# The sorting stages of each pair of heads spread over 19 rows instead of 13, and the next tile's tables eight rows later

## Chip, cores and metric

The kernel runs on one core of a Trainium2 chip. The metric is the device time of one execution in microseconds (us). Inputs are float32. Engines are named as in the profile: PE is TensorE, DVE VectorE, ACT ScalarE, POOL GpSimd, SP SyncE.

## What is computed

Two encoder layers over 528 rows (16 meta tokens and 512 tokens) of width 1024. Each layer has a mixer (layer 0 attention and a short convolution, layer 1 a causal pooling with a small matrix product) and then a product-key expert layer, cut here to what matters:

```
def peer_ffn(x, norm_g, w_query, sub_keys, expert_u, expert_v):
    h = rms_norm(x, norm_g)
    q = (h @ w_query).reshape(t, 8, 2, 128)
    s = einsum('thpc,phkc->thpk', q, keys)           # 128 scores per head and half
    sv, si = top_k(s, 16)
    cand = sv[:, :, 0, :, None] + sv[:, :, 1, None, :]   # 16 x 16 sums per head
    top_s, top_pos = top_k(cand, 16)
    idx = ...                                        # 8 heads x 16 experts per token
    gate = softmax(top_s)
    act = gelu(einsum('tnd,td->tn', expert_u[idx], h))
    return einsum('tn,tnd->td', gate * act, expert_v[idx])
```

So every token needs 128 experts, and of each expert a row of u and a row of v, 4 KB each.

## The kernel before

**Rows.** The expert work goes token by token. A "row" below is one token's 128 experts: one indirect DMA (POOL, L1384) gathers 128 pairs of u and v, 1 MB, into a ring of six groups in the on-chip memory. DVE multiplies the u half with the token's activations that ScalarE laid out, and sums (L1511, "the dot"). After four rows (a quad) DVE and ACT form GELU and gate (L1473 to L1493 on DVE, L1458 on ACT), ACT turns each row's 128 weights into a diagonal matrix w_col (L1464), and PE adds the weighted v half to the output sum (L1404, two calls and four profile records per row). Layer 0 and layer 1 follow each other as eight tiles of 128 rows, tile 0 to tile 7, behind one chunk of 16 meta rows; 1040 rows in all.

**What lets a row start.** gather_pool lets the gather of row r go when the dot of row r-6 has been done (s_dot) and the sum of row r-12 (s_acc), since a group of the ring has room for u of one row and v of two. ScalarE can be eight rows ahead of PE (W_SLOTS).

**The order around a row.** Everything else is hung behind rows by hand, as hooks (at, step): behind row `at` of the tile the engine does the step, before it goes to its next row. While tile j runs, the routing of the next tile is made this way: job j+2 (job 0 is the meta rows, job 1 tile 0, and so on). Four pieces (pairs of heads) have their queries multiplied on PE at rows QUERIED = 7, 27, 47, 67 and the seven rows ahead of each; 15 rows after each of these (SORT) DVE starts topk_stages, thirteen stages with one stage per row: the first two read scores in PSUM, the tenth (split_places, L1180 to L1186), eleventh (look_up, L1194) and twelfth (add_up, L1199, L1200) find places, and the last (number, L1204) writes the expert numbers and raises s_routed. After the fourth piece come logits_vector (L1254), the exponential on ACT (tail_scalar, L1283), gates_vector (L1261 to L1265) and tables_vector (L1277, L1278), which writes the index table from which the next tile gathers.

**The start of a later tile.** start_stages_* prepares the tile after that, from row 88 on. In tiles 2 to 5 it holds the pooling mixer: pool_norm_vector on DVE behind row 96 writes hb (L1308), pool_diff_tensor on PE behind rows 92 to 95 (four matmuls each, L1332, L1333), pool_scalar on ACT behind row 99 (L1349, L1351), pool_mix_tensor on PE behind rows 100 to 103 (L1341), pool_vector behind row 111. The first pool_diff_tensor waits for five things, two of which matter here:

```
pe.wait_ge(s_hf, k + 1)                          # hb written by pool_norm_vector
pe.wait_ge(s_routed, first_piece(job) + 1)       # number() of the fourth piece
```

Tile 1 has start_tensor behind row 98 (which waits for norm_vector behind DVE's row 104) in place of the pooling, tile 6 neither, tile 7 no routing. Tile 0 has its own table (FIRST_QUERIED) with a denser order.

Of the kernel before, what the change touches and what calls it, by code (L numbers as in the profile page):

```python
# [12 lines left out]
P = 128  # L13
# [96 lines left out]
def program(nc, x, x_T, meta_tokens, mixer_small, even_w_in, even_w_out, odd_norm_g, odd_pool_w, odd_pool_scale, ffn_norm_g, peer_w_query,  # L110
# [3 lines left out]
    with ctx:  # L114
# [1098 lines left out]
        TOPK_STAGES = 13  # L1213
# [67 lines left out]
        def tail_scalar(act, job, n, heads=HEADS):  # L1281
            act.wait_ge(s_exp_in, counted(job))
            nc.scalar.activation(soft[0:n, 0:TOPK * heads], soft[0:n, 0:TOPK * heads], ACT.Exp).then_inc(s_exp, 1)  # L1283
# [284 lines left out]
                          (at + TURN_TOOK, lambda p=p: queryT_scalar(act, p, P))]  # L1568
            return hooks

        def routing_vector(dve, job, queried=QUERIED, first=0, done=None):
            hooks = []
            for n, at in enumerate(queried):
                s = first + n
                stages = topk_stages(dve, first_piece(job) + s, s, P)
                hooks += [(at + SORT + i, stages[i]) for i in range(TOPK_STAGES)]
                if done is not None:
                    hooks += [(at + SORT + TOPK_STAGES, lambda s=s: done(dve, s))]
            return hooks
# [69 lines left out]
        @block.scalar  # L1649
        def _(act):  # L1650
            mixer_scalar(act)
            act.wait_ge(s_mproj, 4)
            for c in range(4):
                nc.scalar.copy(META_ROWS[:, 256 * c:256 * c + 256], psum[32 * c:32 * c + META, 0, 0:256]).then_inc(s_mmix, 1)
            act.wait_ge(s_mmix, 4)
            norm_scalar(act, 0, META, META_ROWS)
            transposed_scalar(act, 0, META)
            keep_scalar(act, 0, None)
            act.wait_ge(s_mix, 2)
            norm_scalar(act, 1, P, tile_of(0))  # L1660
            meta_scalar(act)
            transposed_scalar(act, 1, P)
            keep_scalar(act, 1, None)

            def first_query(s):
                query_scalar(act, first_piece(1) + s, P, QUERY_BANK)
                queryT_scalar(act, first_piece(1) + s, P)
            first_query(0)
            tail_scalar(act, 0, P, 2)
            act.wait_ge(s_idx, 1)  # L1670
            stage_u(act, 0, 0)
            take_projected(act, 4)
            take_projected(act, 5)
            take_projected(act, 6)
            first_query(1)
            act.wait_ge(s_piece, 1)
            stage_u(act, 1, 1)
            piece_exponentials(act, 0)
            for i in range(7, 2 * TILES):
                take_projected(act, i)  # L1680

            def tile(j, hooks, more=True):
                take_scalar(act, j - 1 if j else None)
                for c in range(TILE_CHUNKS):
                    stage = []
                    if more or c < TILE_CHUNKS - 1:
                        def next_indices(c=c):
                            if c == TILE_CHUNKS - 1:
                                act.wait_ge(s_idx, j + 2)
                            if isinstance(j, int) and j == 0 and c % 2 and c < TILE_CHUNKS - 1:  # L1690
                                act.wait_ge(s_piece, (c + 1) // 2 + 1)
                            stage_u(act, number(j, c) + 1, c % 2)
                        stage = [(0, next_indices)]
                    columns_scalar(act, j, c, ident, stage + of_chunk(hooks, c))

            def kept(j):
                return [(1, lambda: keep_scalar(act, j + 2, CHUNK + TILE_ROWS * j))]

            def iteration(j, start=()):
                tile(j, kept(j) + routing_scalar(act, j + 2) + [(94, lambda: tail_scalar(act, j + 2, P))] + list(start))  # L1700

            act.wait_ge(s_setup, SETUP_STEPS)
            early = routing_scalar(act, 1, META_QUERIED, 2)
            columns_scalar(act, None, 0, fold, of_chunk(early, 0) + [(12, lambda: piece_exponentials(act, 1))])
            tile(0, [(at - CHUNK, f) for at, f in early if at >= CHUNK] +
                 [(15, lambda: norm_scalar(act, 2, P, tile_of(1))),
                  (19, lambda: piece_exponentials(act, 2)), (20, lambda: pool_norm_scalar(act, 0, 3, META, META_ROWS)),
                  (22, lambda: transposed_scalar(act, 2, P)), (23, lambda: keep_scalar(act, 2, CHUNK)),
                  (33, lambda: piece_exponentials(act, 3))] +
                 routing_scalar(act, 2, FIRST_QUERIED) + [(104, lambda: tail_scalar(act, 2, P))] +  # L1710
                 start_stages_scalar(act, 3, None, tile_of(2), FIRST_START))
            iteration(1, start_stages_scalar(act, 4, None, tile_of(3)))
            iteration(2, start_stages_scalar(act, 5, 1, tile_of(0)))
            for j in range(3, LAST - 1):
                iteration(j, start_stages_scalar(act, j + 3, j - 1, tile_of(j - 2)))
            iteration(LAST - 1)
            tile(LAST, (), more=False)
            take_scalar(act, LAST)

        @block.vector  # L1720
        def _(dve):
            mixer_vector(dve)
            dve.wait_ge(s_iota, 1)

            nc.vector.memset(tv[:, :, :], 0.0).then_inc(s_routed, 1)
            dve.wait_ge(s_routed, 1)

            dve.wait_ge(s_mmix, 4)
            norm_vector(dve, 0, META, META_ROWS, 0)
            add_projected(dve, 2)  # L1730
            add_projected(dve, 3)
            norm_vector(dve, 1, P, tile_of(0), 0)
            for stage in topk_stages(dve, 0, 0, P, meta=True):
                stage()
            logits_vector(dve, 0, P, 2)
            meta_indices_vector(dve)
            gates_vector(dve, 0, P, 2)
            stages = topk_stages(dve, first_piece(1), 0, P)
            for i, stage in enumerate(stages):
                if i == 4:  # L1740
                    meta_gates_vector(dve)
                if i == TOPK_STAGES - 1:
                    dve.wait_ge(s_gateT, 1)
                stage()
            piece_indices(dve, 0)

            def tile(j, hooks):
                for c in range(TILE_CHUNKS):
                    dots_vector(dve, j, c, rows_for((j + 1) % 2), of_chunk(hooks, c))

            def iteration(j, layer, start=()):
                dve.wait_ge(s_hd, j + 2)
                tile(j, routing_vector(dve, j + 2) + tables_hooks(dve, j + 2, layer, 96) + list(start))

            dve.wait_ge(s_meta_rows, 1)
            stages = topk_stages(dve, first_piece(1) + 1, 1, P)
            dots_vector(dve, None, 0, meta_rows.rearrange("p a b -> p (a b)"),
                        [(1 + i, stages[i]) for i in range(TOPK_STAGES)] +
                        [(14, lambda: piece_indices(dve, 1)), (15, lambda: piece_gates(dve, 0))])
            dve.wait_ge(s_hd, 2)  # L1760
            early = routing_vector(dve, 1, META_QUERIED, 2, piece_indices)
            tile(0, [(at - CHUNK, f) for at, f in early] +
                 [(4, lambda: piece_gates(dve, 1)), (21, lambda: norm_vector(dve, 2, P, tile_of(1), 0)),
                  (26, lambda: piece_gates(dve, 2)), (37, lambda: pool_norm_vector(dve, 0, META, META_ROWS)),
                  (40, lambda: piece_gates(dve, 3))] +
                 routing_vector(dve, 2, FIRST_QUERIED) + tables_hooks(dve, 2, 0, 107) +
                 start_stages_vector(dve, 3, None, tile_of(2), FIRST_START) + [(122, lambda: fold_gain_vector(dve))])
            iteration(1, 0, start_stages_vector(dve, 4, None, tile_of(3)))
            iteration(2, 0, start_stages_vector(dve, 5, 1, tile_of(0)))
            for j in range(3, LAST - 1):  # L1770
                iteration(j, 1, start_stages_vector(dve, j + 3, j - 1, tile_of(j - 2)))
            iteration(LAST - 1, 1)
            dve.wait_ge(s_hd, LAST + 2)
            tile(LAST, ())
            gelu_weights(dve, number(LAST, TILE_CHUNKS - 1), QUADS * number(LAST, TILE_CHUNKS) - 1, TILE_CHUNKS % 2, QUADS - 1)
# [85 lines left out]
```

## Time and profile before

| what | us |
|---|---|
| median of three runs | 3090.79 (3089.8 to 3094.43) |
| span of the profiled execution | 3088.0 |
| PE busy | 2642.4 (86%) |
| DVE busy | 2092.2 (68%) |
| ACT, POOL busy | 580.4, 998.7 |
| gathers (software DMA queue) | 1090.59 MB |

The span runs from the first to the last instruction of one execution; for that execution no other time is given, and the three timed runs lie 1.8 to 6.4 us above its span. Busy times overlap one another and say by themselves nothing of what bounds the kernel.

### The profile page before, as it was taken

What the parts mean: (1) busy time and instruction counts of PE and PEld (TensorE: products, weight loads), DVE (VectorE), ACT (ScalarE), POOL (GpSimd) and SP (SyncE); (2) the same over time, 40 slices, a digit from 0 to 9 for tenths busy, and PEclk for the clock granted to TensorE, in tenths of its full rate; (3) what the DMA queues carried; (4) which work ended last, traced back from release to release, by engine and by line L of the source; (5) the groups of instructions that cost most, each with busy time, mean ns of one, the idle gap of its engine ahead of it and who ended that gap; (6) DMA issues with size and microseconds to landing.
All of it is one profiled execution on the core that took longest, in us unless ns stands there. A gap on an engine that the chain in (4) does not pass through costs nothing.

```text
span 3088.0 us, 27335 instructions
## 1 busy us (share of the span) xinstructions
PE 2642.4 (86%) x6960; PEld 1224.5 (40%) x6960; DVE 2092.2 (68%) x6388; ACT 580.4 (19%) x1765; POOL 998.7 (32%) x1107
## 2 busy tenths in 40 slices
PE   8999889897898788868888898888888889877777
PEld 4675434343343333333333434343343334333333
DVE  2133469788688658766788668875877688755555
ACT  1125112111111111112111111121112111111111
POOL 0000033333333333323333333333333333333332
PEclk9999999999999999989999999999999999899999
DMA  3231279999999999999999999999999999999997
GB/s 138 82 128 57 82 294 401 400 389 415 421 421 420 406 421 415 412 420 414 408 415 411 416 416 413 407 412 415 411 416 413 417 410 410 417 421 419 416 416 315
DMA packets 164789, 1137.05 MB, mean 368 GB/s; under 512 B 18560, under 2 KB 19584, under 8 KB 29216
## 3 DMA queue, kind: packets, MB, share of 16 engines
q0 software_dynamic: 149760, 1090.59, 86.1%
q1 hardware_dynamic: 14880, 44.78, 3.9%
q8 instruction: 57, 0.93, 0.1%
q14 instruction: 92, 0.75, 0.1%
HBM read 1133.13 MB, written 2.10 MB: 368 GB/s over the span
## 4 chain that ended last, share of the span: by engine, by line
DMA 50%; PE 30%; DVE 12%; issue 6%; ACT 1%; POOL 1%; POOLq 0%; DVEq 0%
DMA ring_early<-in_peer_vu,idx_u 15%; DMA ring_early<-in_peer_uv,idx_u 15%; PE psum L1404 14%; DMA ring_late<-in_peer_uv,idx_u 12%; DMA ring_late<-in_peer_vu,idx_u 8%; PE psum L1022 4%; DVE ring_early L1511 4%; PE psum L675 3%; PE psum L579 3%; DVE ring_late L1511 2%; PE psum L717 2%; PE psum L611 1%; DVE work L1139 1%; DVE si L1137 1%; PE psum L643 1%
## 5 line engine op out<-in xcount | busy, mean ns | idle before, releaser
L1404 PE MATMUL psum<-ring_early,w_col 128*128 128x512 f32 x2784 | 1349.8, 628 | 262.5 <-ACT w_col L1464 253.9
L1511 DVE SCALAR_TENSOR_TENSOR ring_early<-ring_early,psum 128x1024 f32<-128x1024 f32 x696 | 847.2, 1218 | 434.8 <-DMA ring_early<-in_peer_uv,idx_u 221.2
L1404 PEld LDWEIGHTS psum<-ring_early,w_col 128*128 128x128 f32 x2784 | 546.4, 201 | 981.0 <-issue 852.3
L1404 PE MATMUL psum<-ring_late,w_col 128*128 128x512 f32 x1376 | 669.6, 625 | 116.8 <-ACT w_col L1464 103.9
L1511 DVE SCALAR_TENSOR_TENSOR ring_late<-ring_late,psum 128x1024 f32<-128x1024 f32 x344 | 418.9, 1218 | 209.3 <-DMA ring_late<-in_peer_uv,idx_u 136.9
L1384 POOL DMA_INDIRECT ring_early<-in_peer_vu,idx_u x348 | 329.3, 946 | 619.8 <-DVE ring_early L1511 302.2
L1384 POOL DMA_INDIRECT ring_early<-in_peer_uv,idx_u x348 | 328.1, 943 | 582.9 <-DVE ring_early L1511 323.8
L1464 ACT ACTIVATE w_col<-ident,weight 128x128 f32<-128x128 f32 x1024 | 343.3, 392 | 634.9 <-DVE weight L1493 632.7
L1404 PEld LDWEIGHTS psum<-ring_late,w_col 128*128 128x128 f32 x1376 | 269.6, 200 | 468.5 <-issue 406.4
L1458 ACT ACTIVATE ge<-ga 128x4 f32<-128x4 f32 x260 | 53.4, 205 | 1383.6 <-DVE ga L1479 1383.4
L1022 PE MATMUL psum<-wq,hbT 128*128 128x512 f32 x512 | 270.7, 616 | 24.8 <-DVE work L1139 23.7
L1384 POOL DMA_INDIRECT ring_late<-in_peer_uv,idx_u x172 | 162.3, 944 | 285.3 <-DVE ring_late L1511 168.4
L1384 POOL DMA_INDIRECT ring_late<-in_peer_vu,idx_u x172 | 161.8, 941 | 258.5 <-PE psum L1404 137.8
L1022 PEld LDWEIGHTS psum<-wq,hbT 128*128 128x128 f32 x512 | 101.9, 200 | 157.8 <-issue 129.4
L486 POOL IOTA iota<- 128x16 f32 x1 | 0.1, 145 | 298.4 <-ACT catT L806 298.4
L579 PE MATMUL psum<-w_ring,hT 128*128 128x512 f32 x192 | 84.7, 602 | 5.7 <-DVE hT L856 5.7
L675 PE MATMUL psum<-hT,w_ring 128*128 128x264 f32 x384 | 86.2, 387 | 1.3 <-ACT qkv L753 1.3
L675 PEld LDWEIGHTS psum<-hT,w_ring 128*128 128x128 f32 x384 | 72.7, 190 | 14.7 <-ACT qkv L753 1.6
L579 PEld LDWEIGHTS psum<-w_ring,hT 128*128 128x128 f32 x192 | 36.9, 194 | 51.9 <-issue 50.9
L1511 DVE DVE_READ_ACCUMULATOR ring_early<-ring_early,psum 128x1 f32 x696 | 57.3, 82 | 0.0
L1487 DVE TENSOR_SCALAR ge<-ge 128x4 f32<-128x4 f32 x260 | 43.5, 167 | 20.0 <-ACT ge L1458 20.0
L717 PE MATMUL psum<-w_ring,catT 128*128 128x512 f32 x128 | 56.8, 599 | 0.0
(227 smaller groups left out, 1704.5 us busy)
## 6 DMA issues: line engine op xcount, KB each, us to landing
wq<-in_peer_w_query SPq DMA_DIRECT2D x16, 1024.0 KB, 19.0
w_ring<-in_even_w_in SPq DMA_DIRECT2D x6, 2048.0 KB, 8.1
ring_early<-in_peer_vu,idx_u POOLq DMA_INDIRECT x348, 12.9
ring_early<-in_peer_uv,idx_u POOLq DMA_INDIRECT x348, 12.9
w_ring<-in_even_w_out SPq DMA_DIRECT2D x1, 4096.0 KB, 13.8
ring_late<-in_peer_vu,idx_u POOLq DMA_INDIRECT x172, 12.9
ring_late<-in_peer_uv,idx_u POOLq DMA_INDIRECT x172, 12.9
hT<-in_x_T SPq DMA_DIRECT2D x4, 528.0 KB, 5.1
```

The costliest lines, as they stand in the source:

```text
L579: last = nc.tensor.matmul(psum[0:n, 4 + i % 4, :], hT[:, k, block_of(t)], w_ring[:, g % 2, k, :], start=(k == 0), stop=(k == KD - 1))
L611: return nc.tensor.matmul(dst, lhsT, rhs, start=False, stop=True, skip_group_check=True)
L643: last = nc.tensor.matmul(psum[0:DH, 4 * par, out_cols(b)], vs[par][0:rows, b, :], z_cols(wts, b)[0:rows, :], start=(b == 3), stop=True, s ...
L675: last = nc.tensor.matmul(psum[:, 4 + 2 * (i % 2) + half, 0:HALF], w, hT[:, k, HALF * half:HALF * half + HALF], start=(k == 0), stop=(k == ...
L717: last = nc.tensor.matmul(dst, catT[:, k, cols_of(t)], w_out_sb[:, k, c], start=(i < 4 and k == 0), stop=(k == KD - 1))
L1022: ins = nc.tensor.matmul(dst[0:n, :], hbT[:, k, 0:n], wq[:, k, bass.ts(s, 512)], start=(k == 0), stop=(k == KD - 1))
L1384: nc.gpsimd.indirect_dma_start(pair_cells(at), None, uv_rows if at.side else vu_rows, bass.IndirectOffsetOnAxis(idx_u[par][:, i:i + 1], 0) ...
L1404: ins = nc.tensor.matmul(y_ps[:, half, :], w_col[:, i % W_SLOTS, :], v_cell(at)[:, 512 * half:512 * half + 512], start=False, stop=stop, s ...
L1458: nc.scalar.activation(ge[:, :], ga[:, :], ACT.Exp, scale=-GELU_B).then_inc(s_gexp, 1)
L1464: nc.scalar.activation(w_col[:, i % W_SLOTS, :], base[:, :], ACT.Copy, scale=weight[par][:, i:i + 1]).then_inc(s_wcol, 1)
L1487: c.did(nc.vector.tensor_scalar(ge[:, :], ge[:, :], 1.0, None, ALU.add))
L1511: nc.vector.scalar_tensor_tensor(out=cell, in0=cell, scalar=1.0, in1=rows, op0=ALU.mult, op1=ALU.mult, accum_out=dot[par][:, i:i + 1]).the ...
```

## The change

The routing of iterations 1 to 6 (jobs 3 to 8) uses `paced`: stage i of a piece stands behind row at + SORT + i + i//2, so the offsets 0, 1, 2, ... 12 become 0, 1, 3, 4, 6, 7, 9, 10, 12, 13, 15, 16, 18. For the fourth piece (at = 67) the last four stages move from rows 91, 92, 93, 94 to rows 95, 97, 98, 100. The tables of the next tile start behind row 104 instead of 96, the exponential on ACT behind 102 instead of 94. Nothing is added or removed. Tile 0 and the meta rows keep `in_turn`.

```
+        def paced(i):
+
+            return i + i // 2
+
+        def in_turn(i):
+
+            return i
+
-        def routing_vector(dve, job, queried=QUERIED, first=0, done=None):
+        def routing_vector(dve, job, queried=QUERIED, first=0, done=None, pace=in_turn):
...
-                hooks += [(at + SORT + i, stages[i]) for i in range(TOPK_STAGES)]
+                hooks += [(at + SORT + pace(i), stages[i]) for i in range(TOPK_STAGES)]
...
-                tile(j, kept(j) + routing_scalar(act, j + 2) + [(94, lambda: tail_scalar(act, j + 2, P))] + list(start))
+                tile(j, kept(j) + routing_scalar(act, j + 2) + [(102, lambda: tail_scalar(act, j + 2, P))] + list(start))
...
-                tile(j, routing_vector(dve, j + 2) + tables_hooks(dve, j + 2, layer, 96) + list(start))
+                tile(j, routing_vector(dve, j + 2, pace=paced) + tables_hooks(dve, j + 2, layer, 104) + list(start))
```

On DVE, at row 94 of tile 4 (the dot of row 94 is the first line), the end of the fourth piece stood like this before; the five newton lines and L1308 (hb) follow the last line:

```order
L1511 SCALAR_TENSOR_TENSOR ring_early,dot<-ring_early,psum 128x1024
L1204 SCALAR_TENSOR_TENSOR top_i<-ia,ib 128x32
L1511 SCALAR_TENSOR_TENSOR ring_early,dot<-ring_early,psum 128x1024
L1473 TENSOR_TENSOR ga<-dot 128x4
L1475 SCALAR_TENSOR_TENSOR ga<-ga,dot 128x4
L1479 TENSOR_SCALAR ga<-ga 128x4
L1511 SCALAR_TENSOR_TENSOR ring_early,dot<-ring_early,psum 128x1024
L1485 TENSOR_TENSOR gx<-dot,gateT 128x4
L1487 TENSOR_SCALAR ge<-ge 128x4
L1489 RECIPROCAL ge<-ge 128x4
L1493 TENSOR_TENSOR weight<-gx,ge 128x4
L1254 TENSOR_TENSOR soft<-top_s 128x128
```

In the changed kernel L1308 stands behind row 96 as before, and then, from the second half of row 98 (add_up) to row 100:

```order
L1200 TENSOR_REDUCE ib<-work 128x32
L1511 SCALAR_TENSOR_TENSOR ring_late,dot<-ring_late,psum 128x1024
L1473 TENSOR_TENSOR ga<-dot 128x4
L1475 SCALAR_TENSOR_TENSOR ga<-ga,dot 128x4
L1479 TENSOR_SCALAR ga<-ga 128x4
L1511 SCALAR_TENSOR_TENSOR ring_early,dot<-ring_early,psum 128x1024
L1485 TENSOR_TENSOR gx<-dot,gateT 128x4
L1487 TENSOR_SCALAR ge<-ge 128x4
L1489 RECIPROCAL ge<-ge 128x4
L1493 TENSOR_TENSOR weight<-gx,ge 128x4
L1204 SCALAR_TENSOR_TENSOR top_i<-ia,ib 128x32
```

L1204, which raises s_routed, moved from behind row 94 (two dots ahead of hb) to behind row 100 (four dots behind hb).

PE's order is the same in both kernels. This is row 92 of tile 2, with what each instruction waits for (two_heads_routed is s_routed, pool_input_ready is s_hf):

```order
L1404 MATMUL psum<-ring_early,w_col 128x512 [waits weight_column_ready,rows_landed0]
L1404 MATMUL psum<-ring_early,w_col 128x512
L1332 MATMUL psum<-band,hb 128x128 [waits late_constants_step,pool_weights_scaled,two_heads_routed,meta_rows_placed,pool_input_ready]
L1333 MATMUL psum<-band_prev,prev 128x128
L1332 MATMUL psum<-band,hb 128x128
```

Nothing moved here, but one of the five things waited for comes from a later place of DVE.

On ACT, the exponential of the gates (L1283) moves from a place ahead of pool_scalar (L1351 is its last copy) to one behind it:

```order
 L1351 COPY prev<-hb 128x1024
 L1458 ACTIVATE ge<-ga 128x4
-L1464 ACTIVATE w_col<-ident,weight 128x128 x4
+L1464 ACTIVATE w_col<-ident,weight 128x128 x3
+L1283 ACTIVATE soft<-soft 128x128
+L1464 ACTIVATE w_col<-ident,weight 128x128
 L1458 ACTIVATE ge<-ga 128x4
 L1464 ACTIVATE w_col<-ident,weight 128x128 x4
```

## Rows read from the trace of the kernel before

**Rows 1.** The page: the chain of work that ended last, by engine.

```profile
DMA 50%; PE 30%; DVE 12%; issue 6%; ACT 1%; POOL 1%; POOLq 0%; DVEq 0%
```

**Rows 2.** Windows, tile 4: busy of PE, PEld, DVE, ACT, POOL; clock, DMA share, GB/s.

```profile
1776.00:2102.00 326.00, 284.20 (x689) 128.07 (x687) 246.99 (x762) 60.93 (x193) 120.59 (x129) 0.95 1.01 413
```

**Rows 3.** The page: DMA issues, the last figure being us from issue to landing.

```profile
ring_early<-in_peer_uv,idx_u POOLq DMA_INDIRECT x348, 12.9
```

**Rows 4.** Timeline, DVE: first dots of tiles 4, 5 and 7, last dot of all.

```profile
1775.52 1.22 DVE L1511 SCALAR_TENSOR_TENSOR ring_early<-ring_early,psum 128x1024 f32<-128x1024 f32 x1 [0.73 <-DMA ring_early<-in_peer_vu,idx_u]
...
2101.30 1.22 DVE L1511 SCALAR_TENSOR_TENSOR ring_late<-ring_late,psum 128x1024 f32<-128x1024 f32 x1 [0.72 <-DMA ring_late<-in_peer_vu,idx_u]
...
2753.12 1.22 DVE L1511 SCALAR_TENSOR_TENSOR ring_early<-ring_early,psum 128x1024 f32<-128x1024 f32 x1 [0.72 <-DMA ring_early<-in_peer_vu,idx_u]
...
3073.95 1.22 DVE L1511 SCALAR_TENSOR_TENSOR ring_early<-ring_early,psum 128x1024 f32<-128x1024 f32 x1 [1.24 <-DMA ring_early<-in_peer_uv,idx_u]
```

**Rows 5.** Timeline, DVE, tile 4: rows 91 to 97, then the dots of rows 105, 106.

```profile
2007.13 1.22 DVE L1511 SCALAR_TENSOR_TENSOR ring_early<-ring_early,psum 128x1024 f32<-128x1024 f32 x1 [0.34 <-DMA ring_early<-in_peer_uv,idx_u]
...
2008.86 0.17 DVE L1180 COPY top_s<-tv 128x32 f32<-128x32 f32 x1
...
2010.59 1.21 DVE L1511 SCALAR_TENSOR_TENSOR ring_late<-ring_late,psum 128x1024 f32<-128x1024 f32 x1
...
2012.29 0.76 DVE L1194 TENSOR_TENSOR cand<-cand,sif 128x256 f32<-128x256 f32 x2
...
2013.64 1.22 DVE L1511 SCALAR_TENSOR_TENSOR ring_late<-ring_late,psum 128x1024 f32<-128x1024 f32 x1
...
2015.97 1.21 DVE L1511 SCALAR_TENSOR_TENSOR ring_early<-ring_early,psum 128x1024 f32<-128x1024 f32 x1
...
2017.11 0.19 DVE L1204 SCALAR_TENSOR_TENSOR top_i<-ia,ib 128x32 f32<-128x32 f32 x1
...
2021.71 0.15 DVE L373 TENSOR_SCALAR newton_a<-ss 128x1 f32<-128x1 f32 x1
...
2023.31 1.22 DVE L1511 SCALAR_TENSOR_TENSOR ring_early<-ring_early,psum 128x1024 f32<-128x1024 f32 x1
...
2043.11 1.22 DVE L1511 SCALAR_TENSOR_TENSOR ring_late<-ring_late,psum 128x1024 f32<-128x1024 f32 x1 [0.70 <-DMA ring_late<-in_peer_vu,idx_u]
...
2045.60 1.22 DVE L1511 SCALAR_TENSOR_TENSOR ring_early<-ring_early,psum 128x1024 f32<-128x1024 f32 x1 [1.25 <-DMA ring_early<-in_peer_vu,idx_u]
```

**Rows 6.** What made PE wait ahead of L1332: us in total, times.

```profile
  DVE hb L1308: 1.0, 4
```

**Rows 7.** Timeline, PE, tile 4: differences of row 92, sums of rows 93, 94.

```profile
2023.96 0.38 PE L1332 MATMUL psum<-band,hb 128*128 128x128 f32 x2
...
2024.85 1.88 PE L1404 MATMUL psum<-ring_late,w_col 128*128 128x512 f32 x4
...
2027.46 1.88 PE L1404 MATMUL psum<-ring_early,w_col 128*128 128x512 f32 x4
```

**Rows 8.** Timeline, PE: sixteen sums behind a gap (tile 4), sixteen without (tile 1).

```profile
2012.95 8.74 PE L1404 MATMUL psum<-ring_early,w_col 128*128 128x512 f32 x16 [3.80 <-ACT w_col L1464]
...
1047.75 7.03 PE L1404 MATMUL psum<-ring_early,w_col 128*128 128x512 f32 x16
```

**Rows 9.** Windows behind that gap, columns as in rows 2.

```profile
2013.00:2016.00 3.00, 3.00 (x4) 1.43 (x5) 3.00 (x8) 2.22 (x7) 1.28 (x2) 0.50 1.01 418
```

**Rows 10.** Timelines, PE and POOL: end of the sum of row 103 and the gather of row 115.

```profile
2054.22 1.03 PE L1341 MATMUL psum<-pool_w,hbT 128*128 128x256 f32 x4
...
2055.15 0.94 POOL L1384 DMA_INDIRECT ring_early<-in_peer_uv,idx_u  x1 [1.62 <-PE psum L1404]
```

**Rows 11.** Timelines, tile 0, row 14: its gather behind an empty queue, and its dot.

```profile
473.10 0.94 POOL L1384 DMA_INDIRECT ring_early<-in_peer_uv,idx_u  x1 [1.93 <-PE psum L1404]
...
478.56 1.22 DVE L1511 SCALAR_TENSOR_TENSOR ring_early<-ring_early,psum 128x1024 f32<-128x1024 f32 x1 [0.27 <-DMA ring_early<-in_peer_uv,idx_u]
```

## The prediction

> **What bounds the kernel now.** I read the chain that ended last first, then the windows of the tiles, then DVE's, POOL's and PE's timelines around the sorting. Half of the chain is DMA [rows 1], and in tile 4 the DMA engines are busy without a break (share 1.01) at 413 GB/s, while PE is busy 284 of 326 us and DVE 247 [rows 2]. The busy shares don't say whether DVE's bursts cost anything. The distance between a row's gather and its dot does. It is 12.9 us in the median [rows 3], and a gather that finds the queue empty needs only 473.10 to 478.56 = 5.46 us until its dot starts [rows 11]. So in the middle of a tile every gather waits some 7 us behind others. The data of a row come every 2.49 us (2043.11 to 2045.60), and DVE stands idle 0.70 to 1.25 us until they land [rows 5].
>
> How much could a smoother DVE give? Tile 4 takes 2101.30 - 1775.52 = 325.8 us for 128 rows, tile 7, which has no sorting, (3073.95 - 2753.12) = 320.8 us for 127 rows [rows 4]. At 2.49 us per row these would be 318.7 and 316.2: 7.1 and 4.6 us of late landings. The difference, 2.5 us, is the most that all routing and pooling cost a tile, so six tiles hold 15 us at the very most. Within a sorting burst the path shows no break. The dot of row 91 still waited for its data, at 2007.13; that of row 94 started at 2015.97, 8.84 us later, where three steps make 7.47: DVE is 1.4 us behind. Two rows later it is in step again, with hb's stage still to come (2021.71) [rows 5]. A lag of 1.4 us out of a reserve of 7 us delays nothing. So I price the gain of the spreading at 0; if the reserve were not there it would be that lag, 1.4 us for each of 24 bursts.
>
> **The change part by part.**
>
> *Stages moved.* They are the same instructions, so DVE's busy time stays. The new place of the fourth piece meets pool_norm_vector. Counted from DVE's rows, with 2.49 us per row as the step: a dot alone costs 1.14 us (2015.97 to 2017.11), with the GELU argument 1.73 (2007.13 to 2008.86), with the weights 1.70 (2010.59 to 2012.29), split_places 1.73 (2008.86 to 2010.59), look_up 1.35 (2012.29 to 2013.64), add_up 2.33 - 1.14 = 1.19 (2013.64 to 2015.97), pool_norm_vector 1.60 (2021.71 to 2023.31) [rows 5]. Now row 95 takes 1.73 + 1.73 = 3.46 (0.97 behind), row 96 1.70 + 1.60 = 3.30 (1.78 behind), row 97 1.14 + 1.35 = 2.49 (1.78), row 98 2.33 (1.62), row 99 1.73 (0.86). Row 100's dot starts 0.9 us late, and behind its dot and weights (1.70) comes number, 0.2 us. With c the time at which row 100's data land, s_routed is raised at c + 0.9 + 1.9 = c + 2.8. DVE's own lag again stays below the reserve.
>
> *The wait that this adds.* In tiles 2 to 5, PE waits behind row 92 for s_routed and for hb. Until now hb came last and PE waited 1.0 us for it in four times together [rows 6]; its first difference started at 2023.96 [rows 7]. The row 100 of that tile is due five steps ahead of the dot of row 105, at 2043.11 - 12.45 = 2030.7 [rows 5], so the release moves to 2033.5, 9.5 us later. Nothing else is on PE's list that it could do: all sums from row 93 on are queued behind. Three things follow.
> First, the clock. PE will have stood idle for about 8 us. Behind an idle stretch of 3.80 us the granted clock was 0.50, the 1.2 GHz level, for the next 3 us [rows 9], and sixteen sums took 8.74 us in place of 7.03, 1.7 us more [rows 8]. I add 1.7.
> Second, the gathers. A difference and a row's sum take 2.61 us (2024.85 to 2027.46) [rows 7]; 0.93 us after a sum POOL starts the gather that waited for it (2054.22 to 2055.15) [rows 10]. The gather of row 105 needs the sum of row 93: c + 2.8 + 2.61 + 1.7 + 0.93 = c + 8.0. Its dot is due at c + 12.45, so 4.4 us remain where 5.46 are needed [rows 11]: 1.0 us lost. The next three gathers come every 2.61 us against a step of 2.49, which makes 1.4 us. From row 109 on no difference stands between the sums and PE is faster than the DMA.
> Third, ACT. pool_scalar, behind row 99, waits for the last difference, at about c + 13, and DVE's weights behind row 104 need the exponential that ACT does after it. This holds DVE some 2 to 3 us, but at a time when the dots of rows 105 to 108 are late anyway and the gathers hang on PE; I price it at 0 behind the 1.4. If it were not covered it would add those 2 to 3 us.
>
> Sum: 4 tiles x 1.4 = 5.7 us. Late landings that any tile has (some 7 us in tile 4, in steps) give PE time where one falls between rows 96 and 105; I take 0.7 off the sum for that. Bounds of one place: nothing, if the clock stays at the upper level and the wait is a little shorter (5.46 against 4.4 + 1.7), and 3.5 to 4 us, if the slow clock lasts twice as long and the hold of DVE is not covered.
>
> *Tables and exponential later.* logits, gates and tables go from rows 96, 99, 100 to 104, 107, 108. The next tile's first indices are staged behind row 112, which ACT reaches when DVE is at row 116, eight rows after the table. They cost 0, since DVE idles 0.70 to 1.25 us in each such row [rows 5]. Were the table late, the next tile's first gathers would be late by the same time. Tiles 1 and 6 have no pooling: in tile 1 start_tensor waits for DVE's row 104 before and after, and in tile 6 nothing waits. Tile 0 is unchanged. No SP transfer is moved: the layer 1 loads hang on queries of tile 2, whose rows stay.
>
> The time: the profiled execution spans 3088.0 us, the median of the runs is 2.8 us more. 3090.8 + 5.0 = 3096 us.
>
> One rule bears on the price of an empty queue. The Trainium skill, "DMA: Bandwidth & Descriptors", section "Anatomy of one DMA - SWDGE (gpsimd) path", fits a transfer's time as about 2.0 us and its bytes at 436 GB/s; for 1 MB that is an estimate of 4.4 us, against 5.46 from issue to dot in this trace. By the page 4.4 us would just do and each place would cost next to nothing at first, some 0.4 us by row 108; the row decides here. "TensorE: Matmul & The Clock Gate", section "HAM oscillation - how this bites in real kernels", in the same skill, says that a kernel whose PE waits for data falls back to the slow clock at every wait; by that rule, and by the trace, the 8 us wait is paid a second time when it ends.
>
> **The rivals.**
> *The reserve holds* (0.27): PE's wait is there, yet the gathers still come in time. Then the time is 3090 to 3092. For it speaks that the margin missed is only 1.0 to 1.4 us out of 12.9 and that with the upper clock there would be 0.7 us to spare; against it, that a wait of half this length already brought the lower clock [rows 8, 9].
> *The queue runs dry by 1 to 2 us per place* (my forecast, 0.48): 3093 to 3099, likeliest 3096.
> *PE, ACT and DVE wait in a ring* (0.18): the same wait, but pool_scalar's hold of ACT, the late weights of row 104 and the slow clock add to the late gathers. At 3.5 to 5 us per place the time is 3105 to 3111. It decides as soon as the dot of row 105 waits for DVE and not for its data.
> *DVE's bursts did cost* (0.07): part of the 2.5 us per tile comes back; at half of it in six tiles, 7 us less, less PE's wait; 3084 to 3088. Against it speaks the reserve of 7 us. It is the rival on the other side, and it decides where the distance from gather to dot in a burst falls under 5.5 us, which the trace shows in tile 0 only, and tile 0 is left alone.
>
> **How the numbers follow.** 0.2% (6.2 us) is about what a measurement tells from no change. Of my forecast's 0.48 about a quarter lies over 3097, which with the ring gives slower 0.32. The reserve holding, and the rest of the forecast, give the same 0.62. Faster takes most of the last case, 0.06. The range reaches from 3088 (reserve held, and a little gained) to 3105 (the ring's lower end); the likeliest case alone has 3093 to 3099.
>
> **What would show it.** In the changed profile, L1332 has a wait on DVE's L1204 four times, of 7 to 9 us each, and PE's clock is at the lower level behind it. The gathers of rows 105 to 108 in tiles 2 to 5 start 4 to 5 us ahead of their dots and not 12.9, and the DMA share of those 10 us falls below 1. Tiles 1 and 6 keep their length. The tables' wait shows nowhere. I am wrong if DVE isn't late at row 100, or if a tile without pooling changes by over 1 us.

## The result

| | median us | runs | ratio to before, 95% interval |
|---|---|---|---|
| before | 3090.76 (3086.58 to 3095.16) | 16 | |
| changed | 3096.39 (3093.92 to 3100.07) | 16 | 1.0017 (1.001 to 1.0023) |

The changed kernel is 5.6 us slower, 0.17%, and the interval excludes no change. The forecast was 3096 us. The profiled execution of the changed kernel took 3095.89 us, 1.7 more than its span of 3094.2.

**The profile after.** First the line of the page that answers to [rows 1]: DMA's share of the chain falls from 50% to 46% and PE's rises from 30% to 37%.

```profile
DMA 46%; PE 37%; DVE 9%; issue 6%; POOL 1%; ACT 1%; POOLq 0%; DVEq 0%
```

Next what made PE wait ahead of L1332, the answer to [rows 6]: in place of 1.0 us for hb, 30.9 us for the last sorting stage, four times.

```profile
  DVE top_i L1204: 30.9, 4
```

Then tile 4 around row 100. DVE's timeline shows, in this order, the dot of row 95, which still waits for its data, the last stage, the dot of row 104, DVE's hold ahead of that row's weights, and the dots of rows 105, 106, 108 and 109:

```profile
2018.01 1.22 DVE L1511 SCALAR_TENSOR_TENSOR ring_early<-ring_early,psum 128x1024 f32<-128x1024 f32 x1 [0.46 <-DMA ring_early<-in_peer_vu,idx_u]
...
2033.10 0.18 DVE L1204 SCALAR_TENSOR_TENSOR top_i<-ia,ib 128x32 f32<-128x32 f32 x1
...
2041.46 1.22 DVE L1511 SCALAR_TENSOR_TENSOR ring_late<-ring_late,psum 128x1024 f32<-128x1024 f32 x1 [0.60 <-DMA ring_late<-in_peer_vu,idx_u]
...
2047.09 0.17 DVE L1487 TENSOR_SCALAR ge<-ge 128x4 f32<-128x4 f32 x1 [4.32 <-ACT ge L1458]
...
2047.79 1.21 DVE L1511 SCALAR_TENSOR_TENSOR ring_late<-ring_late,psum 128x1024 f32<-128x1024 f32 x1
...
2048.93 1.22 DVE L1511 SCALAR_TENSOR_TENSOR ring_early<-ring_early,psum 128x1024 f32<-128x1024 f32 x1
...
2053.22 1.22 DVE L1511 SCALAR_TENSOR_TENSOR ring_early<-ring_early,psum 128x1024 f32<-128x1024 f32 x1 [0.35 <-DMA ring_early<-in_peer_vu,idx_u]
...
2057.30 1.22 DVE L1511 SCALAR_TENSOR_TENSOR ring_early<-ring_early,psum 128x1024 f32<-128x1024 f32 x1 [1.90 <-DMA ring_early<-in_peer_vu,idx_u]
```

PE's timeline there, the answer to [rows 7]: the first difference of row 92 behind a wait of 7.65 us, the sums of rows 93 and 94.

```profile
2033.43 0.77 PE L1332 MATMUL psum<-band,hb 128*128 128x128 f32 x2 [7.65 <-DVE top_i L1204]
...
2035.28 3.51 PE L1404 MATMUL psum<-ring_late,w_col 128*128 128x512 f32 x4
...
2039.51 1.88 PE L1404 MATMUL psum<-ring_early,w_col 128*128 128x512 f32 x4
```

POOL's timeline: the gathers of rows 104, 105, 108 and 109 (106 and 107 lie between them at the same distance of 2.61 us).

```profile
2029.37 0.94 POOL L1384 DMA_INDIRECT ring_late<-in_peer_vu,idx_u  x1 [1.46 <-DVE ring_late L1511]
2039.55 0.94 POOL L1384 DMA_INDIRECT ring_late<-in_peer_vu,idx_u  x1 [9.24 <-PE psum L1404]
...
2047.38 0.94 POOL L1384 DMA_INDIRECT ring_early<-in_peer_vu,idx_u  x1 [1.67 <-PE psum L1404]
2049.10 0.94 POOL L1384 DMA_INDIRECT ring_early<-in_peer_vu,idx_u  x1 [0.78 <-DVE ring_late L1511]
```

ACT's timeline, the copies of pool_scalar behind row 99:

```profile
2044.93 1.07 ACT L1349 COPY hbT<-psum 128x512 f32<-128x512 f32 x2 [10.33 <-PE psum L1333]
```

And windows (columns as in [rows 2]) over the same stretch:

```profile
2031.00:2036.00 5.00, 2.56 (x9) 2.21 (x10) 3.83 (x13) 1.59 (x6) 0.00 (x0) 0.50 0.92 338
2036.00:2039.00 3.00, 3.00 (x8) 1.39 (x7) 0.78 (x2) 0.00 (x0) 0.00 (x0) 0.58 0.13 44
2039.00:2042.00 3.00, 3.00 (x18) 2.04 (x17) 2.26 (x6) 0.00 (x0) 0.94 (x1) 1.00 0.34 66
2042.00:2045.00 3.00, 3.00 (x16) 1.97 (x15) 0.77 (x3) 0.07 (x1) 1.17 (x2) 1.00 0.96 377
```

The kernel before, in the window that holds the same rows, kept its DMA engines busy without a break:

```profile
2036.00:2039.00 3.00, 3.00 (x8) 1.33 (x7) 1.75 (x3) 0.00 (x0) 1.07 (x2) 1.00 1.00 418
```

Read together: PE stands until DVE's L1204. For 9.24 us POOL waits for PE and lets no gather go. From 2036 to 2042 the DMA engines move 44 and 66 GB/s. The gather of row 108 is then 2053.22 - 2047.38 = 5.84 us ahead of its dot, where the median before was 12.9 [rows 3] and the least in rows 11 was 5.46.

### The profile page after: what moved, and what is told of

The parts are those of the page before. It is cut to its first block, busy times and chain, and to the rows that moved or that the text cites. A ratio compares the mean times of both kernels' runs of the same rounds, so it can differ in the third digit from the quotient of the medians.

```text
span 3094.2 us, 27335 instructions
## 1 busy us (share of the span) xinstructions
PE 2637.4 (85%) x6960; PEld 1225.5 (40%) x6960; DVE 2094.9 (68%) x6388; ACT 579.8 (19%) x1765; POOL 1001.9 (32%) x1107
## 4 chain that ended last, share of the span: by engine, by line
DMA 46%; PE 37%; DVE 9%; issue 6%; POOL 1%; ACT 1%; POOLq 0%; DVEq 0%
PE psum L1404 19%; DMA ring_early<-in_peer_uv,idx_u 17%; DMA ring_early<-in_peer_vu,idx_u 16%; DMA ring_late<-in_peer_uv,idx_u 9%; PE psum L1022 5%; DMA ring_late<-in_peer_vu,idx_u 4%; DVE ring_early L1511 3%; PE psum L675 3%; PE psum L579 3%; PE psum L717 2%; PE psum L611 1%; DVE ring_late L1511 1%; DVE work L1139 1%; DVE si L1137 1%; PE psum L643 1%
```

## The experiments

The theory: PE's in-order wait for the last stage, made longer by the clock behind it, lets the gathers run dry at four places. A "place" is the stretch around rows 92 to 112 of one of the tiles 2 to 5, the ones with the pooling. Rivals: the spreading or the later tables cost by themselves; the ring over ACT and DVE carries the loss; DVE's bursts matter. All times are medians; each kernel was timed against the kernel before on its chip.

| kernel | us | before there | ratio, 95% interval |
|---|---|---|---|
| fourth piece in turn | 3090.91 | 3091.28 | 1.0 (0.9991 to 1.0009) |
| wait for the read | 3092.88 | 3091.28 | 1.0005 (0.9996 to 1.0014) |
| tables only | 3091.11 | 3091.28 | 1.0003 (0.9994 to 1.0012) |
| last stage at 100 | 3091.89 | 3090.56 | 1.0004 (0.9995 to 1.0013) |
| last stage at 102 | 3113.55 | 3091.28 | 1.007 (1.0056 to 1.0083) |
| filled wait | 3090.36 | 3090.56 | 0.9997 (0.9988 to 1.0006) |
| start later | 3089.73 | 3090.56 | 0.9997 (0.9988 to 1.0006) |
| copies behind row 100 | 3096.28 | 3090.56 | 1.0018 (1.0009 to 1.0027) |
| two stages per row | 3115.87 | 3090.8 | 1.0085 (1.0072 to 1.0099) |
| four stages per row | 3200.25 | 3090.8 | 1.0355 (1.0339 to 1.0371) |

### Is it the fourth piece?

```
+                step = in_turn if n == 3 else pace
-                hooks += [(at + SORT + pace(i), stages[i]) for i in range(TOPK_STAGES)]
+                hooks += [(at + SORT + step(i), stages[i]) for i in range(TOPK_STAGES)]
```

> The changed kernel, but the fourth piece of each tile keeps its thirteen rows in a row (number behind row 94); the first three stay spread and the tables stay late. If PE's wait for the fourth piece's last stage is the whole cost, the time is that of the kernel before, 3091 us within 2, and no gather of rows 105 to 108 starts under 10 us ahead of its dot. If spreading the stages or the later tables cost something by themselves, about three quarters of the 5.6 us or more stay: 3095.

3090.91 us, ratio 1.0. The last stage was no longer what L1332 waited for:

```profile
  DVE hb L1308: 0.7, 3
```

Eighteen of the 24 pieces stay spread and the tables stay late; the loss is gone, and in tiles 2 to 5 every gather of rows 105 to 108 stands 12.9 us or more ahead of its dot. So neither of these costs a measurable time.

### Is it the wait alone?

```
-                pe.wait_ge(s_routed, first_piece(job) + 1)
+                pe.wait_ge(s_read, first_piece(job))
```

The differences go to PSUM banks that the sorting has finished reading after its second stage, so s_read is enough.

> The changed kernel with every stage where it is, but the first pool_diff_tensor waits for the scores of the fourth piece to have been read (s_read, behind row 83) in place of its last stage (s_routed, behind row 100). By the theory of PE's wait 3091 us within 2: L1332 waits for hb again, under 0.5 us each. If the lag of VectorE around row 96 or ScalarE's hold were the cost, the time stays at 3096.

3092.88 us, ratio 1.0005 (0.9996 to 1.0014), with DVE's order exactly that of the changed kernel: no change from before that could be told, though the interval is wide enough to reach into the lowest part of the changed kernel's. The trace is clearer than the time. PE's wait for hb was again 0.7 us in three times, and the gathers of rows 105 to 108 in tiles 2 to 5 stand 11.2 us or more ahead of their dots, where in the changed kernel they have 5.4 to 8.3.

### Do the tables cost?

The kernel before, with 94 and 96 made 102 and 104.

> The kernel before with only the tables and the exponential eight rows later. By the prediction's step on the tables: 3091 us within 2, no wait on them anywhere. The rival, that the late exponential holds ScalarE or the next tile's first gathers, would show as first dots of a tile up to some us late and 3093 or more.

3091.11 us, 0.2 under before, interval 0.9994 to 1.0012. They don't.

### One stage, two doses

```
+                at_stage = [i for i in range(TOPK_STAGES)]
+                if n == 3 and queried is QUERIED:
+                    at_stage[12] = 18     # 20 in the other kernel
-                hooks += [(at + SORT + i, stages[i]) for i in range(TOPK_STAGES)]
+                hooks += [(at + SORT + at_stage[i], stages[i]) for i in range(TOPK_STAGES)]
```

on the kernel before, with the tables of the change.

> The kernel before, with only the last stage of the fourth piece moved from row 94 to row 100 and the tables to 104. VectorE isn't late at row 100 here, so PE is released at c + 1.9 and not at c + 2.8. By PE's wait each place loses 1.4 - 0.9 = 0.5 us: 3093 us, between before and changed. If the time is that of the changed kernel, the 0.9 us of VectorE's lag don't matter and the working has a wrong term; if it is that of before, the floor of 5.5 us is not reached.

> The kernel before, with only the last stage of the fourth piece moved from row 94 to 102 (and the tables to 104, which must follow it). Every other stage keeps its place. PE is released about 3.5 us later than in the changed kernel. By PE's wait each of four places loses 1.4 + 3.5 = 4.9 us: 3091 + 20 = 3111 us, within 3. If spreading is the cost, nothing is spread here and the time is 3091.

At row 100: 3091.89 us, 1.3 over before, with an interval of -1.5 to +4.0 us that holds 0, the 2 us expected, and the lower end of the changed kernel's 3.1 to 7.1. So this run doesn't settle DVE's 0.9 us. PE waited 32.6 us in four times, a little longer than in the changed kernel. The last stage ended at c + 1.8 in tiles 4 and 5, as expected, but at c + 2.8 in tiles 2 and 3, where the data of rows 99 and 100 came 0.9 us late; so two of the four places had the changed kernel's release after all. And at the places themselves the loss is not 0.5 us each: from the dot of row 96 to that of row 112 the four tiles took 43.9, 45.9, 45.4 and 44.0 us against 42.6, 42.6, 42.5 and 42.6 before, 8.9 us together, most of which came back elsewhere (last section). At row 102: 3113.55 us, 22.3 over (expected 20), and PE's wait was

```profile
  DVE top_i L1204: 48.9, 4
```

4 us more per place than at row 100, and the time is (22.3 - 1.3) / 4 = 5.2 us more per place. So one stage of 0.2 us, moved eight rows with nothing spread, makes the whole effect and more. Up to row 100 the reserve and what is given back take most of it.

### Is the clock part of it?

```
+                pe.wait_ge(s_poolw, 1)
+                pe.wait_ge(s_read, first_piece(job))
+                for f in range(8):
+                    nc.tensor.matmul(FA, ident[:, :], pool_w[:, f % 4, :, :].rearrange("p c n -> p (c n)"), start=True, stop=True)
                 pe.wait_ge(s_hf, k + 1)
```

on the changed kernel.

> The changed kernel with eight useless matmuls of 128x512 in front of the wait behind row 92, into the bank that the differences then overwrite: about 7 us of work inside a wait of 7.7, so that PE isn't idle. The stages are all in their places. If the lower clock behind the wait costs the 1.7 us that I put in, the gathers of rows 105 to 108 come 1.7 us earlier, 4 places lose nearly nothing, and the time is 3091 to 3092 although PE does more. If the clock is no part of it, 3096 or, if the filling overruns the wait, more.

3090.36 us: ratio 0.9997 to before, while the changed kernel has 1.0017. PE's timeline in tile 4 shows the filling, the difference, the sum of row 93 and the second difference:

```profile
2023.18 7.03 PE L1328 MATMUL psum<-pool_w,ident 128*128 128x512 f32 x16
2031.00 0.46 PE L1336 MATMUL psum<-band,hb 128*128 128x128 f32 x2 [0.79 <-DVE top_i L1204]
...
2031.96 1.88 PE L1408 MATMUL psum<-ring_late,w_col 128*128 128x512 f32 x4
2033.68 0.38 PE L1336 MATMUL psum<-band,hb 128*128 128x128 f32 x2
```

From the release to the second difference it is 2.68 us; in the changed kernel it was 2038.62 - 2033.43 = 5.19. The granted clock of the stretch was 1.00:

```profile
2025.00:2034.00 9.00, 8.21 (x28) 4.07 (x27) 7.93 (x19) 1.59 (x6) 1.41 (x2) 1.00 0.86 358
```

In tiles 3 to 5 the wait ends at the same stage as without the filling; only the clock behind it differs. In the median, useless work bought the 5.6 us back. But the queue still ran thin, and the places still lost something. This is tile 4: a window behind the release, and the hold of DVE ahead of row 105:

```profile
2034.00:2037.00 3.00, 3.00 (x18) 2.04 (x17) 0.79 (x3) 0.00 (x0) 0.94 (x1) 1.00 0.33 82
```

```profile
2042.15 0.17 DVE L1491 TENSOR_SCALAR ge<-ge 128x4 f32<-128x4 f32 x1 [1.94 <-ACT ge L1462]
```

From the dot of row 96 to that of row 112 the four places took 2.0, 0.5, 0.5 and 1.1 us more than in the kernel that waits for the read, which has the same order on DVE: 4.1 us together, where the changed kernel lost 10 (worked out below, under the loss per place). In tile 2 the filling took 8.34 us and overran the wait: the differences started at c + 5.1, against c + 3.0 in the other tiles. In tiles 3 to 5 the gather of row 105 left at c + 6.6, 5.85 us ahead of the dot's due time; the dot came late because DVE waited for ACT, not because its data were missing. So the filling saved 6 of the 10 us at the places, and the remaining 4 don't show in the time because as much comes back elsewhere (last section). The filled wait with ACT's copies behind row 100 was not run.

### The whole start four rows later

```
-            iteration(2, start_stages_tensor(pe, 5, 1))
+            iteration(2, start_stages_tensor(pe, 5, 1, 92))
```

and the same `at` of 92 for tiles 3 to 5 and for ACT and DVE, on the changed kernel.

> The changed kernel with the whole start of a later tile (pool_norm, differences, copies, mix, pool_vector, norms, transposes) four rows later on all engines in tiles 2 to 5: differences behind rows 96 to 99, hb behind row 100. PE comes to row 96 when VectorE is at row 100, so the wait for the last stage shrinks to under 2.5 us. By PE's wait: 3091 within 2. If the end of the tile then gets too tight (start_tensor behind row 118, copies behind 122), the first gathers of the next tile are late and it is more.

3089.73 us, ratio 0.9997; PE waited 1.0 us in four times, for hb and no longer for the last stage. This keeps the spreading and gives back its loss, but is no faster than before.

### Does the ring over ACT and DVE carry the loss?

```
-                    (at + 11, lambda: pool_scalar(act, k))
+                    (at + 12, lambda: pool_scalar(act, k))
```

on the changed kernel.

> The changed kernel with ScalarE's pool_scalar behind row 100 and not 99, so that the exponential that VectorE needs at row 104 is done before ScalarE waits for PE's differences. PE's wait for the last stage stays 7.7 us. If the ring over ScalarE and VectorE adds to the loss, the time falls, by up to 2 us per place, to 3088 to 3092, and the step from the dot of row 104 to that of 105 falls from 6.3 us to about 2.5. If that hold is covered by the late gathers, as I priced it, the time stays at 3096 within 2 while the step gets shorter.

3096.28 us, the changed kernel's time. DVE's timeline in tile 4, the dots of rows 104, 105 and 106:

```profile
2040.21 1.22 DVE L1511 SCALAR_TENSOR_TENSOR ring_late<-ring_late,psum 128x1024 f32<-128x1024 f32 x1 [0.65 <-DMA ring_late<-in_peer_vu,idx_u]
...
2043.93 1.22 DVE L1511 SCALAR_TENSOR_TENSOR ring_late<-ring_late,psum 128x1024 f32<-128x1024 f32 x1 [1.73 <-DMA ring_late<-in_peer_vu,idx_u]
...
2046.97 1.22 DVE L1511 SCALAR_TENSOR_TENSOR ring_early<-ring_early,psum 128x1024 f32<-128x1024 f32 x1 [1.82 <-DMA ring_early<-in_peer_vu,idx_u]
```

The 4.32 us hold is gone, the step from row 104 to 105 fell from 6.33 to 3.72 us (2.5 was expected), and DVE waits for DMA in its place. The hold was covered by the late gathers, as priced. This run also shows what a gather needs behind a queue that had really run dry: that of row 105 left at 2038.55, 5.38 us ahead of its dot.

### Do bursts cost, and how large is the reserve?

```
+                per = 2 if queried is QUERIED else 1     # 4 in the other kernel
-                hooks += [(at + SORT + i, stages[i]) for i in range(TOPK_STAGES)]
+                hooks += [(at + SORT + i // per, stages[i]) for i in range(TOPK_STAGES)]
```

on the kernel before.

> The kernel before, with two sorting stages behind each row in tiles 1 to 6: a piece's thirteen stages in 7 rows and not 13, the contrary of the change; tables as before. From the rows of before the stages sum to about 13.1 us per piece, and seven rows leave VectorE some 7.4 us beside the dots, so it gets about 5.7 us behind in each of 24 bursts. By the step that a lag inside the reserve of 7.4 us (12.9 - 5.5) costs nothing: 3091 to 3093 us. If bursts cost their lag: 3091 + 24 x 4 us, 3190.

> The same with four stages behind each row: a piece in four rows, VectorE about 13.1 - 4.2 = 8.9 us behind in each burst, over the reserve of 7.4 us. By the reserve each burst loses about 1.5 us, some more where PE's queries come on top: 3091 + 36 to 80 us. If the reserve is larger than I think, 3091; if every us of lag costs, over 3250.

3115.87 us (+25) and 3200.25 us (+109). Both expectations miss: 0 to 2 and 36 to 80. (The first one's price for bursts that cost their lag, 24 x 4 us, doesn't fit its own lag either: 24 x 5.7 would be 137 us.) The size of the lag was wrong, as DVE's timeline of a burst in tile 4 shows. Two per row, the dots of rows 22, 27 and 28:

```profile
1841.72 1.22 DVE L1511 SCALAR_TENSOR_TENSOR ring_early<-ring_early,psum 128x1024 f32<-128x1024 f32 x1 [1.25 <-DMA ring_early<-in_peer_vu,idx_u]
...
1860.47 1.21 DVE L1511 SCALAR_TENSOR_TENSOR ring_late<-ring_late,psum 128x1024 f32<-128x1024 f32 x1
...
1864.86 1.21 DVE L1511 SCALAR_TENSOR_TENSOR ring_early<-ring_early,psum 128x1024 f32<-128x1024 f32 x1
```

Four per row, rows 22 and 25:

```profile
1883.69 1.22 DVE L1511 SCALAR_TENSOR_TENSOR ring_early<-ring_early,psum 128x1024 f32<-128x1024 f32 x1 [1.25 <-DMA ring_early<-in_peer_vu,idx_u]
...
1903.25 1.21 DVE L1511 SCALAR_TENSOR_TENSOR ring_early<-ring_early,psum 128x1024 f32<-128x1024 f32 x1
```

The lags are 1864.86 - 1841.72 - 6 x 2.49 = 8.2 us (I had 5.7) and 19.56 - 7.47 = 12.1 us (I had 8.9). Less the reserve of 7.4 us that is 0.8 and 4.7 us per burst, times 24: 19 and 112 us, against 25 and 109 measured. Taken the other way, the lags less the measured losses per burst (25 / 24 = 1.0 and 109 / 24 = 4.6 us) give a reserve of 7.2 and 7.5 us. So the reserve from the two distances (12.9 less 5.5) is confirmed from the other side, and a burst of 1.4 us, as the kernel before has it, lies far inside it. Why the lags themselves were longer than counted was not worked out.

## Why the prediction was right

*The bound and the gain of 0.* Right. The row taken for the empty queue [rows 11] was not quite one, since the gather of row 13 had left 2.95 us earlier (470.15); the 5.38 us of the kernel with the copies behind row 100, behind a queue that was dry, bears the 5.46 out. With the fourth piece in turn and the others spread, tiles 1 to 6 took, first dot to first dot, 325.6, 349.7, 325.5, 326.3, 325.7 and 326.6 us; before it was 324.4, 349.9, 325.3, 325.8, 325.4 and 326.4. That profiled execution took 3095.58 us, 4.7 over the kernel's median; its tile 1 starts 4.0 us later than before's, so most of that lies ahead of the tiles compared here. None of the three kernels with spreading and without the long wait (fourth piece in turn, wait for the read, start later) is faster than before.

*DVE's time at row 100.* Right to 0.1 us. In tile 4 the dot of row 95 had its data at 2018.01, so c, the time at which row 100's data are due, is five steps later, 2030.46; L1204 ended at 2033.28, c + 2.8.

*The clock.* Right in kind, too small in size. I added 1.7 us from the sixteen sums behind a gap of 3.80 us; in tile 4 a difference and a sum took 5.19 us in place of 2.61, 2.6 us more, and the gather of row 105 started at c + 9.1, not c + 8.0. In tiles 2, 3 and 5 they took 4.12, 5.00 and 4.91 us.

*The loss per place.* From the dot of row 96 to that of row 112, tiles 2 to 5 took 43.2, 44.0, 45.1 and 44.5 us. The kernel that waits for the read has the same order on DVE and no wait; there they took 41.7, 41.6, 41.8 and 41.7. That is 1.5, 2.4, 3.3 and 2.8 us per place, 10 us together and not 5.7. The place that lost least, tile 2, is the one whose slow clock was shortest (4.12 us). That the total still came out at 5.6 is because a part is given back elsewhere, which I had not foreseen (last section); the 0.7 us that I took off for late landings is far from covering it. So the mechanism was right, but the number was right partly by luck, by two errors of opposite sign: each place lost nearly twice what I had, and some 4 us came back.

*ACT's hold.* It was 4.3 us, not 2 to 3, and cost nothing in the changed kernel, as the one with the copies behind row 100 shows. In the filled wait, where the gathers leave earlier, it is what the dot of row 105 waits for: covered here doesn't mean free.

*The tables.* Nothing, as said.

*The rivals.* With the clock at the upper level the data of row 105 would have come in time, as the margin of 0.7 us said: in the filled wait 0.4 us were left (12.45 - 6.6 - 5.46), and the time was that of the kernel before. The ring did form, and by the sign that I had set for it (the dot of row 105 waits for DVE and not for its data) it would have been the ring's case; that sign was badly chosen, since without the hold the dot waited for its data instead and the time stayed. The estimate of 4.4 us from the Trainium skill's fit ("DMA: Bandwidth & Descriptors", section "Anatomy of one DMA - SWDGE (gpsimd) path") did not bear out for issue to dot: 5.84 us behind its gather, the dot of row 108 had still waited 0.35 us for data. What the Trainium skill says of a PE that waits for data ("TensorE: Matmul & The Clock Gate", section "HAM oscillation - how this bites in real kernels"), that it falls back to the slow clock, agrees with the trace, where the granted clock was 0.50 behind 7.65 us of idling.

*The signs.* The four waits, the lower clock behind them and the thin DMA share came as said. The distances didn't: the gathers of rows 105 to 108 in tile 4 stood 8.2, 6.8, 5.5 and 5.8 us ahead of their dots, not 4 to 5; with 5.46 us needed from gather to dot, as the prediction itself had it, they could hardly be less, and what comes late is the dot. And a tile without pooling did change by over 1 us, which I had named as a sign of being wrong: tile 6 went from 326.4 to 325.1 us. It got shorter, and that is part of the time given back. The chances of "slower" add up to 0.30 (0.12 + 0.18), not 0.32.

## What to carry to other kernels

Where rows are taken in order, it isn't enough that an engine has room for a stage at a later row, if another engine waits for that stage: look at what waits for its semaphore, and at which row that waiter stands. The reserve is the distance from issue to use less the least such distance; a delay inside it is free, and what goes over it is lost at every place again, though here some of it came back later. A wait for more than is needed (the last sorting stage, where the end of reading would do) costs nothing until something moves, and then hides the reason.

## What was not expected of the hardware

The DMA engines are not in step. In the changed kernel's tile 4, their share fell to 0.13 and 0.34 between 2036 and 2042, which is 3 x 0.87 + 3 x 0.66 = 4.6 us of lost moving, yet the dot of row 104, whose gather was issued at 2029.37 and was the last one out, still had to wait for its data until 2041.46. So most of the engines had finished it by 2036, some 5 us ahead of the last one (an inference from the shares; no single engine was looked at). The last engine decides when a row has landed, and a thin queue shows in the share before a dot waits for it: in the filled wait's tile 4 the share was 0.33 from 2034 to 2037, and the dots of rows 105 and 106 (2042.85, 2043.98) found their data there.

Behind a dry queue some time comes back. In the profiles whose four places ran dry or, in the filled wait, thin (changed, last stage at 100 and 102, filled wait, copies behind row 100) tile 6, which has no such wait, took 325.1, 323.9, 324.6, 324.9 and 323.6 us; in those where they didn't (before, fourth piece in turn, wait for the read, tables only, start later) 326.4, 326.6, 326.6, 326.2 and 326.5. The means are 324.4 and 326.5, 2 us apart. This is only part of it. Put beside the time over the kernel before, the losses at the four places (from row 96 to row 112, in one profile each; the first three against the kernel that waits for the read, the last two against before) are 10.1 against 5.6 us (changed), 4.1 against -0.2 (filled wait), 11.9 against 5.7 (copies behind row 100), 8.9 against 1.3 (last stage at 100) and 27.5 against 22.3 (at 102): 4.3 to 7.6 us came back in each, however much was lost. So a loss of some 4 us at the places didn't show in the time at all. That the engines start level again behind a dry queue and hide each other's late steps for a while would explain it; this was not tried by itself.
